# A two-layer diffusion backbone with expert lookup: the second layer's outputs finished token-major

**Profiler page.** One profiled execution on the slowest core, in us unless ns is written; L12 is line 12 of the kernel. 1 busy time (PEld: TensorE's weight loads), 2 busy tenths in 40 slices (PEclk: granted clock), 3 DMA queues, 4 the chain that ended last, 5 costly groups with the idle time before them and its releaser, 6 DMA issues.

```text
span 4034.3 us, 35187 instructions
## 1 busy us (share of the span) xinstructions
PE 3220.7 (80%) x10192; PEld 1473.3 (37%) x10192; DVE 2828.4 (70%) x6522; ACT 1108.2 (27%) x2378; POOL 2534.4 (63%) x2564
## 2 busy tenths in 40 slices
PE   6899899788877777787777887867777777777777
PEld 4654645355422222232222446432222222222223
DVE  2288887547667677898775988886666767666672
ACT  4333523233222222222221325112222222222222
POOL 0045565335667777766777755767777777777774
PEclk8899999899999999999999999989999999999999
DMA  7678888999999999999999987979999999999998
GB/s 274 241 282 330 278 326 310 392 392 385 409 389 410 405 404 398 404 336 401 406 408 401 369 331 251 364 288 410 407 408 399 409 406 392 409 402 390 409 408 303
DMA packets 394013, 1485.72 MB, mean 368 GB/s; under 512 B 44124, under 2 KB 46878, under 8 KB 377952
## 3 DMA queue, kind: packets, MB, share of 16 engines
q0 software_dynamic: 368640, 1342.34, 85.9%
q1 hardware_dynamic: 25184, 141.13, 9.0%
HBM read 1480.42 MB, written 2.88 MB: 368 GB/s over the span
## 4 chain that ended last, share of the span: by engine, by line
DMA 30%; PE 26%; POOL 20%; issue 11%; DVE 9%; ACT 3%; SPq 0%; DVEq 0%; ACTq 0%; POOLq 0%
POOL rows_ring L704 20%; DMA rows_ring<-in_peer_v,idx 18%; PE psum L1023 10%; DMA rows_ring<-in_peer_u,idx 9%; PE psum L793 8%; DVE rows_ring L1614 3%; PE psum L923 2%; DMA rows_ring<-in_peer_v,idx_c 1%; DVE mix L1629 1%; DMA ring<-in_ada 1%; PE psum L914 1%; PE psum L937 1%; PE psum L780 1%; ACT area L1247 1%; PE psum L749 1%
## 5 line engine op out<-in xcount | busy, mean ns | idle before, releaser
L1023 PE MATMUL psum<-rows_ring,diag 128*128 128x512 f32 x4352 | 2167.9, 623 | 634.1 <-DMA rows_ring<-in_peer_v,idx 531.5
L1614 DVE SCALAR_TENSOR_TENSOR rows_ring<-rows_ring,psum 128x1024 f32<-128x1024 f32 x1024 | 1248.5, 1220 | 680.1 <-DMA rows_ring<-in_peer_u,idx 658.0
L1023 PEld LDWEIGHTS psum<-rows_ring,diag 128*128 128x128 f32 x4352 | 753.4, 191 | 1965.5 <-DMA rows_ring<-in_peer_v,idx 1310.7
L704 POOL DMA_INDIRECT rows_ring<-in_peer_v,idx x1024 | 966.7, 944 | 523.3 <-PE psum L1023 322.4
L704 POOL DMA_INDIRECT rows_ring<-in_peer_u,idx x1024 | 983.0, 960 | 393.0 <-issue 286.6
L1275 ACT ACTIVATE diag<-ident,wts 128x128 f32<-128x128 f32 x1152 | 438.0, 398 | 1697.8 <-PE psum L1023 1695.0
L704 POOL DMA_INDIRECT rows_ring<-in_peer_u,idx_c x256 | 292.6, 1143 | 381.2 <-DVE idx_c L1601 214.0
L704 POOL DMA_INDIRECT rows_ring<-in_peer_v,idx_c x256 | 291.9, 1140 | 178.3 <-DVE mix L1629 73.8
L793 PE MATMUL psum<-area,ring 128*128 128x128 f32 (+2 forms) x1600 | 388.1, 401 | 7.9 <-ACT area L1121 6.4
L1614 DVE SCALAR_TENSOR_TENSOR rows_ring<-rows_ring,area 128x1024 f32<-128x1024 f32 x256 | 312.5, 1222 | 55.7 <-DMA rows_ring<-in_peer_u,idx_c 54.3
L793 PEld LDWEIGHTS psum<-area,ring 128*128 128x128 f32 x1600 | 244.8, 199 | 156.1 <-issue 121.3
(11 more groups left out here) (205 smaller groups left out, 2366.4 us busy)
## 6 DMA issues: line engine op xcount, KB each, us to landing
ring<-in_ada SPq DMA_DIRECT2D x48, 1024.0 KB, 9.3
ring<-in_win SPq DMA_DIRECT2D x32, 1024.0 KB, 8.0
ring<-in_wout SPq DMA_DIRECT2D x16, 1024.0 KB, 8.0
ring<-in_wq SPq DMA_DIRECT2D x16, 1024.0 KB, 8.0
rows_ring<-in_peer_u,idx POOLq DMA_INDIRECT x1024, 7.7
rows_ring<-in_peer_v,idx POOLq DMA_INDIRECT x1024, 7.7
ring<-in_dft SPq DMA_DIRECT2D x12, 1024.0 KB, 7.7
rows_ring<-in_peer_u,idx_c POOLq DMA_INDIRECT x256, 6.4
```

The source lines that it names most:

```text
L704: pool.indirect_dma_start(row(table, k), None, (peer_u, peer_v)[table], bass.IndirectOffsetOnAxis(ap=idx_of(grp, u)[:, k:k + 1], axis=0)). ...
L1023: m = pe.matmul(acc[:, b, :], diag[:, k % 4, :], row(1, k)[:, b * 512:(b + 1) * 512], start=(u % PEER_HEADS == 0 and k == 0), stop=last)
L1614: dve.scalar_tensor_tensor(out=row(0, k), in0=row(0, k), scalar=1.0, in1=h, op0=ALU.mult, op1=ALU.mult, accum_out=dots[(u + UNIT0[grp]) % ...
```

**Old kernel.**

- median of 3 runs: 4027.95 us (4026.01 to 4033.96)
- profiled execution: 4036.07 us, span 4034.3 us
- busy: PE 80%, DVE 70%, POOL 63%, ACT 27%
- q0, the gathers: 1342.34 MB, 85.9% of 16 engines' span
- HBM read: 1480.42 MB, 368 GB/s over the span
- L1275, ACT diagonal 128x128: x1152, mean 398 ns
- L1023, PE matmul 128x512 of the expert sum: x4352, mean 623 ns

**Reference program.**

```python
def peer(h, wq, keys, u_tab, v_tab):          # per token: 8 heads x 16 picked experts
    ...
    ue = jnp.take(u_tab, it, axis=0)          # 128 rows of 1024 for each token
    ve = jnp.take(v_tab, it, axis=0)
    a = jax.nn.gelu(jnp.einsum('td,ted->te', xt, ue))
    return jnp.einsum('te,ted->td', gt * a, ve)

def layer(x, mod, P, rope, k_ext, v_ext):
    ...
    x = x + g_m * mixed                       # g_m, g_f: one value per feature
    h = rmsnorm(x, P['norm_ffn_g']) * (1.0 + sc_f) + sh_f
    x = x + g_f * peer(h, P['peer_wq'], P['peer_keys'], P['peer_u'], P['peer_v'])
    return x, k, v
```

**Patch.** The second layer's `bk` jobs no longer transpose the expert sum. The gate is spread over partitions instead (`gr`: ScalarE makes diagonals of it, TensorE multiplies them by a matrix of 1/1024, ScalarE scales by 1024), the residual is transposed to token-major ahead of time (`xr`), and VectorE multiplies the sum by the gate and adds the residual (`finish`), from PSUM directly for the last latent tile. The token-major rows lie in the weight ring (latent) and in the context scores' place (context). Each half tile is stored as soon as it is done. The context jobs of `gr` and `xr` stand in the second layer's latent mixer between norm and scaling, the latent ones at that mixer's end. The final transposes, copies and stores are gone. The tables of turns and of PSUM banks are new too; of these only the last entries are shown.

```diff
 TURNS_PE = (
...
-    16, 1, 9, 1, 433, 113, 241, 40, 1406)
+    760, 2, 12, 1, 9, 1, 3, 5, 16, 1, 9, 1, 433, 117, 241, 51, 1403)
 TURNS_ACT = (
...
-    5, 5, 784, 2, 6, 5, 16, 2, 12, 1, 9, 1, 412, 16, 36, 11, 34, 16, 34, 29, 34, 26, 34, 12, 34, 25, 34, 2, 13, 16, 1401)
+    13, 5, 765, 2, 6, 5, 16, 2, 12, 1, 9, 1, 412, 18, 36, 11, 34, 16, 34, 28, 34, 29, 34, 12, 34, 23, 34, 3, 13, 28, 1401)
@@ -123,6 +123,11 @@
+def token_rows(st):
+    return [("gr", DEPTH - 1, st, half) for half in range(2)] + [("xr", DEPTH - 1, st, i) for i in range(2 * NT[st])]
 def mixer_jobs(l, st):
@@ -150,7 +155,7 @@
     else:
-        jobs = norm(0) + scaled(0) if l else js("f3:0 f3:1 f3:2 f3:3 hf:0 hf:1 hf:2 hf:3")
+        jobs = norm(0) + token_rows(C_) + scaled(0) if l else js("f3:0 f3:1 f3:2 f3:3 hf:0 hf:1 hf:2 hf:3")
         jobs += js("qk:0 vt:0 hs:0 vt:1 vt:2 rot:0 vt:3 hy:0 ck:0 hy:1 hy:2 hy:3 hy:4 hy:5 su:0 ut:0 su:1 ut:1 "
@@ -164,7 +169,7 @@
             jobs += [("wr", l, st, j) for j in range(KC)]
-    return jobs
+    return jobs + (token_rows(L_) if (l, st) == (DEPTH - 1, L_) else [])
@@ -268,7 +273,7 @@
         "df": "y_ready", "cv": "cv_ready", "wo": "x_ready", "wq": "pq_ready", "wr": "pr_ready", "tok": "tok_ready", "ka": "key0_read",
-        "kb": "key1_read", "ht": "u_free", "bk": "back_read"}
+        "kb": "key1_read", "ht": "u_free", "bk": "back_read", "gr": "gr_ready", "xr": "xr_ready"}
 def read_value(job):
@@ -372,14 +377,15 @@
 BANKED = ("mod", "modT", "f1", "f2", "f3", "hf", "qk", "vt", "hs", "rot", "hy", "ck", "ko", "su", "ut", "sp", "df", "cv", "wo", "wq", "wr",
-          "tok", "ka", "ht", "bk")
+          "tok", "ka", "ht", "bk", "gr", "xr")
+UNBANKED = [("bk", grp, t, half) for grp in (2, 3) for t in range(NT[GROUPS[grp][1]]) for half in range(2)]
 H_BANK = 2
 ON_PE = [grp for grp, (_, st) in enumerate(GROUPS) if st == L_ or grp in SPLIT]
 BANK, BANK_BEFORE, FENCE_BEFORE, _user, _digits = {}, {}, {}, {}, iter(BANKS)
 for _job in ORDER["PE"]:
     if _job[0] == "fence" and _job[3] == 0:
         FENCE_BEFORE[_job] = [_user[_b] for _b in range(2 if _job[2] == L_ else 4, 8) if _b in _user]
-    elif _job[0] in BANKED or _job[0] == "rms" and _job[3] % 4 == 0:
+    elif _job[0] in BANKED and _job not in UNBANKED or _job[0] == "rms" and _job[3] % 4 == 0:
         for _one in (_job, ("kb", *_job[1:])) if _job[0] == "ka" else (_job,):
@@ -468,6 +474,10 @@
             return out_tok[L_][:, k // 4, k % 4 * P:k % 4 * P + P] if st == L_ else out_tok[C_][:, k, :]
+        def token_place(st, i):
+            return ring[:, i * D_MODEL:(i + 1) * D_MODEL] if st == L_ else scores[C_][:, i * D_MODEL:(i + 1) * D_MODEL]
@@ -554,10 +564,9 @@
         idx_ready best_ready gexp_ready
-        left_free u_free gelu_ready w_ready diag_ready v_free acc_read ht_mm back_mm back_read
-        dve_link act_link pads_ready wlink topk_link y_mm y_copied""".split()
+        left_free gr_diag gr_mm gr_ready xr_mm xr_ready row_done u_free gelu_ready w_ready diag_ready v_free acc_read ht_mm back_mm back_read
+        dve_link act_link pads_ready wlink topk_link y_stored""".split()
         s = {n: sem(n) for n in names}
-        y_stored = [sem("y_stored0"), sem("y_stored1")]
         landed = [sem(f"landed{k}") for k in range(SLOTS)]
@@ -685,12 +694,13 @@
             sp.wait_ge(s["cache_stored"], 32 * DEPTH)
-            for t in range(TILES):
-                sp.wait_ge(s["y_copied"], t + 1)
-                dst = y_sample[t * P:(t + 1) * P, :] if t < LAT_TILES else y_prompt
-                sp.dma_start(dst, row(0, t % 2)).then_inc(y_stored[t % 2], 16)
-            sp.wait_ge(y_stored[0], 16 * 3)
-            sp.wait_ge(y_stored[1], 16 * 2)
+            for i in range(2 * TILES):
+                st, t, half = (C_, 0, i) if i < 2 else (L_, i // 2 - 1, i % 2)
+                sp.wait_ge(s["row_done"], i + 1)
+                dst = y_sample[t * P:(t + 1) * P, :] if st == L_ else y_prompt
+                cols = slice(half * 512, half * 512 + 512)
+                sp.dma_start(dst[:, cols], token_place(st, 1 + t)[:, cols]).then_inc(s["y_stored"], 16)
+            sp.wait_ge(s["y_stored"], 16 * 2 * TILES)
@@ -966,6 +976,19 @@
                         ).then_inc(s["wr_mm"], 1)
+            def gr(l, st, half, g):
+                pe.wait_ge(s["gr_diag"], done("gr", l, st, half))
+                pe.matmul(g, ones[:], tmp[:, half, :], start=True, stop=True).then_inc(s["gr_mm"], 1)
+            def xr(l, st, i, g):
+                t, half = i // 2, i % 2
+                pe.wait_ge(s["x_ready"], done("wo", l, st, KC - 1))
+                for k in range(4):
+                    a = COLS[st].start + t * P
+                    m = pe.transpose(g[:, k * P:(k + 1) * P], xT[:, 4 * half + k, a:a + P], ident[:])
+                m.then_inc(s["xr_mm"], 1)
@@ -1039,7 +1062,7 @@
                       "hs": hs, "rot": rot, "ck": ck, "ko": ko, "hy": hy, "su": su, "ut": ut, "sp": sp_, "df": df, "cv": cv,
-                      "wo": wo, "wq": wq_, "wr": wr, "tok": tok, "ka": keys_of}
+                      "wo": wo, "wq": wq_, "wr": wr, "tok": tok, "ka": keys_of, "gr": gr, "xr": xr}
             unbanked = {"fence": fence, "as": att_scores, "at": att_transpose, "av": att_values,
@@ -1056,7 +1079,7 @@
                     unbanked[kind](a, b, n)
-                elif kind in ("ht", "bk"):
+                elif kind == "ht" or kind == "bk" and not GROUPS[a][0]:
                     before = BANK_BEFORE.get(job)
@@ -1067,13 +1090,6 @@
                         add(a, b, n)
-            pe.wait_ge(s["back_read"], 2 * GROUP_TILE0[-1] + 2 * LAT_TILES)
-            for t in range(TILES):
-                if t >= 4:
-                    pe.wait_ge(s["y_copied"], t - 3)
-                for k in range(KC):
-                    m = pe.transpose(psum[:, 2 * (t % 4) + k // 4, k % 4 * P:k % 4 * P + P], xT[:, k, t * P:(t + 1) * P], ident[:])
-                m.then_inc(s["y_mm"], 1)
@@ -1213,12 +1229,32 @@
+            def gr(l, st, half, g):
+                act.wait_ge(s["mod_ready"], done("modT", l, C_, 11))
+                act.wait_ge(s["qn_ready"], done("hs", l, st, 4))
+                act.wait_ge(s["ab_ready"], done("f3", l, L_, LAT_TILES - 1))
+                for k in range(4):
+                    m = act.activation(tmp[:, half, k * P:(k + 1) * P], ident[:], ACT.Copy,
+                                       scale=modTs[l % 2][:, G_F + 4 * half + k, st:st + 1])
+                m.then_inc(s["gr_diag"], 1)
+                act.wait_ge(s["gr_mm"], done("gr", l, st, half))
+                if st == C_:
+                    act.wait_ge(s["idx_ready"], PICK[phase(l, C_), PEER_HEADS - 1] + 1)
+                act.activation(token_place(st, 0)[:, half * 512:half * 512 + 512], g, ACT.Copy, scale=float(D_MODEL)
+                               ).then_inc(s["gr_ready"], 1)
+            def xr(l, st, i, g):
+                act.wait_ge(s["xr_mm"], done("xr", l, st, i))
+                act.copy(token_place(st, 1 + i // 2)[:, i % 2 * 512:i % 2 * 512 + 512], g).then_inc(s["xr_ready"], 1)
             def ka(l, st, i, g):
                 act.wait_ge(s["ka_mm"], done("ka", l, st, i))
                 act.copy(key_dst(st, i, 0), grid(g, 4)).then_inc(s["key0_read"], 1)
             jobs = {"rms": rms, "rsd": rsd, "xn": xn, "mod": mod, "f1": lambda l, st, n, g: sine(l, st, 0), "f2": lambda l, st, n, g: sine(l, st, 1),
-                    "f3": f3, "hf": hf, "qk": qk, "hs": hs, "vt": vt, "ko": ko, "hy": hy, "su": su, "ut": ut, "wq": wq_, "wr": wr, "ka": ka}
+                    "f3": f3, "hf": hf, "qk": qk, "hs": hs, "vt": vt, "ko": ko, "hy": hy, "su": su, "ut": ut, "wq": wq_, "wr": wr, "ka": ka, "gr": gr, "xr": xr}
@@ -1276,8 +1312,9 @@
                 act.wait_ge(s["v_free"], (tile + 1) * PEER_HEADS * TOPK + ROWS)
-
-                act.wait_ge(s["back_mm"], 2 * tile)
+                act.wait_ge(s["back_mm"], 2 * min(tile, GROUP_TILE0[2]))
+                if tile > GROUP_TILE0[3]:
+                    act.wait_ge(s["row_done"], 2 * (tile - GROUP_TILE0[2]))
                 if grp in SPLIT:
@@ -1315,13 +1352,8 @@
                 elif kind == "close":
-                    if a in ON_PE:
+                    if a in ON_PE and tile_of(a, b) < TILES * DEPTH - 1:
                         close_tile(a, tile_of(a, b))
-            for t in range(TILES):
-                act.wait_ge(s["y_mm"], t + 1)
-                if t >= 2:
-                    act.wait_ge(y_stored[t % 2], 16 * (t // 2))
-                act.copy(row(0, t % 2), psum_cols[:, t % 4 * 1024:t % 4 * 1024 + 1024]).then_inc(s["y_copied"], 1)
@@ -1651,6 +1683,24 @@
                 m.then_inc(s["back_read"], 1)
+            def finish(grp, t, half):
+                l, st = GROUPS[grp]
+                tile = GROUP_TILE0[grp] + t
+                dve.wait_ge(s["gr_ready"], done("gr", l, st, half))
+                dve.wait_ge(s["xr_ready"], done("xr", l, st, 2 * t + half))
```

(20 more changed lines are left out.)

**Effect.** About level: a run takes 0.17% less time than it did.

The changed kernel takes 4026.86 us, median of 13 runs (4017.16 to 4037.17). The ratio is 0.9983, 95% interval 0.9975 to 0.9992: 7 us less, between 3 and 10. The forecast was 11.3 us less. One run of the changed kernel in a later set took 10982.64 us, which nothing on record explains; no ratio or interval here counts it.

The account below looks back on a forecast made before the run. A chain the change shortens bounds the end; expert-row gathers bound nearly all else in the last 1,300 us. 4027.95 - 11.3 = 4016.65, nothing certain for the mixer; predicted 4016.5 us, range 4009 to 4023.

Parts of the forecast that it names:

- The forecast for this piece: Tail behind the last matmul at 4016.85 us: 3.1 us of VectorE, at most 3.05 of store, ending 4023.0, 11.3 less.
- The other tiles are stored during the gathers: Outputs of all tiles but the last: stored while expert rows are gathered, with no cost added.
- the latent rows' jobs would hide: Behind the key scores: 12 to 15 us of TensorE and ScalarE, free since these idled 32.45 and 26.84 us.
- up to 3 us may show: Context tile's four jobs inside the latent mixer's norm: about 6 us of ScalarE, up to 3 us possibly visible.
- a DMA share of 0.97: At the latent mixer's norm: share 0.97, so the mixer isn't the limit; later it falls to 0.74 and it is.
- May move it a few us either way: New turns of the jobs: a few us either way; overlap of mixer and context experts might break.

**Why the prediction was right in kind, and too good by some four microseconds.**

**What made the kernel faster is its tail, and that was foreseen.** In the old kernel the last accumulating matmul is followed by a copy, transposes, updates, forty more transposes and then five copies and five stores through two buffers. That took 17.45 us. In the new one VectorE multiplies and adds from PSUM and the last two half tiles are stored: 5.30 us, 12.15 less. The forecast for this piece was 6.15 us, 3.1 for four VectorE operations (measured 2.86, from 4016.80 to 4019.66) and at most 3.05 for the store (2.44). This term was right within a microsecond. The whole kernel gained 7 us, so about 5 were lost elsewhere.

**The step that failed priced the other stores at nothing.** It said "The other tiles are stored during the gathers", and added no cost. They are stored there, and that costs: the old tail moved 2.6 MB when nothing was gathered, and the change moved 2.1 MB of it into a stretch in which the DMA engines are full (a DMA share of 1.02 at 403 GB/s). With each early store made four times the kernel ran at 1.0024 of the old time instead of 0.9983, 16.5 us for three more sets, so 5.5 us for one, give or take 2. From 2710 to 3960 us that kernel's gathers moved 6.4 MB less and its stores 6.3 MB more, both kernels at 405 GB/s; at that rate 2.1 MB take 5.2 us. With the early stores left out the changed kernel came to 0.9971, 4.4 us better, which by itself isn't clear of the spread. The traces give a smaller figure at this size: the last 1,024 gathers took 1356.1 us on average in four profiles of kernels with these stores and 1352.7 in five without, 3.4 us. So by these two measures the stores cost some 3.4 to 5.5 us, most or all of the 5 that are missing. The Trainium skill, in "DMA: Bandwidth & Descriptors", section "Issuing engines are not separate DMA queues", says that DMAs started by SyncE, ScalarE or GpSimd run on the same 16 engines and interleave. These traces agree: SyncE's stores took their 6.3 MB out of what GpSimd's gathers got.

**That the latent rows' jobs would hide was right.** These are the gate and residual jobs of the latent tiles, behind the key scores. In the changed kernel they held ScalarE for 12.3 us (2668.63 to 2680.92), where 12 to 15 were forecast, and TensorE was still idle for 14.30 us behind its share of them. With all added jobs in the old order and no use made of their rows, the mixer lengthened by 3 us in all, and the gathers lost their 3 us at its other end.

**The same jobs of the context tile, in the norm, do show; "up to 3 us may show" allowed it, but the sum took nothing for it, and the reason given was wrong.** It was argued that a DMA share of 0.97 there means that the mixer isn't the limit. Yet with these jobs added to the kernel before, and their rows unused, ScalarE's scaling began 7.7 us behind the first normed column instead of 0.8, and the 64 gathers of that stretch, the first of the second layer's context experts, took 95.3 us instead of 92.2. The jobs were priced at about 6 us of ScalarE and held it for 9.3, of which it waited 4.6 for TensorE. With the same jobs at the mixer's end, in the old order, the kernel ran at 0.9972 instead of 0.9983, again within the spread; but the 256 gathers during which this mixer runs took 463.9 and 464.4 us in the two kernels that have the jobs late, and 468.6 and 470.8 in the two that have them in the norm. The kernel before took 466.9. So by single traces this term is worth some 2 to 4 us against the kernel before, an estimate from these gather times.

**The new order cost something alone, and nothing that shows beside the jobs.** With only the order exchanged the kernel ran at 1.0012 (1.0002 to 1.0022), and the mixer took 426.5 us instead of 416.2. With the added jobs in it, the changed kernel and the same kernel in the old order were equal, 0.9983 and 0.9983. In the new order the context jobs do not slow the mixer's start (its first 64 gathers took 90.4 us with them and 90.7 without); why the order is slower later on stays open. "May move it a few us either way" was as much as could be said.

**The absolute time missed for a second reason.** The forecast of 4016.5 us was built on a median of 4027.95 us from three runs. Thirteen runs of the old kernel gave 4033.74, later sets of 29, 24 and 23 runs gave 4034.72, 4036.00 and 4036.47. As a ratio the forecast was 0.9972, the measured one 0.9983. The measured 4026.86 us lies 10.4 us above the forecast and 3.9 above the stated range of 4009 to 4023: 5.8 of the 10.4 are the base, the rest is the smaller gain.

**What stays open.** How the 5 us divide. The stores are shown by enlargement, which takes for granted that one set costs a third of three; the traces put them lower. Moving the context jobs, with the stores left in, brought the ratio to 0.9972, leaving the stores out brought it to 0.9971, and with both away it was 0.9970. Each of these carries about plus or minus 0.0012, so no run fixes the mixer's share.

**What to carry to other kernels.**

A tail is worth shortening to its last data dependency, but work that is "moved under" a stretch is free only if it uses something that the stretch has to spare. Where the DMA engines are full, price stores in bytes over the stretch's own rate (2.1 MB at 403 GB/s here, 5.2 us), also when another engine issues them; and where a term is too small to stand out of the run-to-run spread, enlarge it (four stores for one) rather than take it away.

**What the runs showed of the hardware.**

Stores from SBUF to HBM, made four times each, cost the gathers from HBM to SBUF as much as their bytes would at the common rate, though the two go opposite ways: 16.5 us for 6.3 MB more, with 6.4 MB fewer gathered from 2710 to 3960 us and 405 GB/s in both kernels. A half-tile store took 6.1 us from issue to landing in that kernel and 4.0 in the changed one (medians).

A run of the same kernel differs from the next by up to 20 us (4017.16 to 4037.17), and a part of it is there before the first gather: that came between 208.78 and 214.45 us in ten profiles whose kernels are alike up to that point.
